# Two-block transformer kernel: the low score products read the 64 rows that hold data instead of 128 rows with zeros

## The chip, the cores and the metric

The kernel runs on one core of one Trainium2 chip. The metric is the device time of one execution in microseconds (us), the median of repeated runs. Beside it stands one profiled execution, from which all durations of single instructions come. The engines are named as in the profile: PE is TensorE (PEld its weight loads), DVE is VectorE, ACT is ScalarE, POOL is GpSimd, SP the queue that issues most of the DMAs.

## The reference, cut to what matters

Two model blocks run one after the other on 512 tokens of width 1024, in float32. The first block has a retention mixer (8 heads of 64), an RWKV mixer, cross attention over 256 memory tokens and an MLP. The second has grouped-query attention (8 query heads, 2 key heads of 64), a gated spatial MLP and a merge of both. The change touches only two products: the retention scores and the attention scores.

```python
def retention_chunkwise(q, k, v):
    ...
    s = jnp.einsum('bnihd,bnjhd->bnhij', qc, kc) * dmask[None, None]
    intra = jnp.einsum('bnhij,bnjhe->bnihe', s, vc)
    ...

def block_attention(q, k, v):
    ...
    def one_block(q_blk):
        s = jnp.einsum('bhgqd,bhkd->bhgqk', q_blk, kt).astype(jnp.float32) * scale
        p = jax.nn.softmax(s, axis=-1).astype(vt.dtype)
        return jnp.einsum('bhgqk,bhkd->bhgqd', p, vt)
```

The kernel computes retention without chunks, over all 512 tokens at once with the decay as a mask.

## The kernel before

**Slabs.** All weights are cut into 189 slabs of 128 rows by 1024 numbers. For each slab a DMA brings the raw weights (`w_raw`, four buffers), ScalarE rounds them to a high part (`w_hi`, line 378, format float32r), GpSimd subtracts to get the low part (`w_lo`, line 313), and TensorE makes 24 matmuls of 512 columns: high by high, high by low, low by high (lines 1329 to 1331, eight times). VectorE takes the result out of the bank (line 791 and others). The inputs too are split in a high and a low part. Three products in the fast format replace one exact float32 product.

**Order.** Each engine has its own program, written out by hand in the order of the slabs, and semaphores hold them together. Between two slabs TensorE gets small pieces of other work: `scores(h)` and `ret_out(f)` of the retention after the slabs `S_RET` to `S_RET + 7`, and `scores2(i)`, `transposes2(i-1)` and `out2(n)` of the second block's attention after the slabs from `S_ATTN` on.

**Scores of the retention.** A head has 64 features. The product of a head's queries and keys would need high by high, low by high and high by low. The kernel stacks the keys' high part (64 rows) and low part (64 rows) in one operand of 128 rows, `k_stack`, and the queries' high part twice in `q_twice`. One matmul, 128 rows deep, then gives two of the three products (line 1363). The third is key high by query low: line 1364 uses the same 128 rows of `k_stack` with `q_low`, which holds the queries' low part in the 64 rows over the keys' high part and zeros in the other 64. There are two buffers of each, by the parity of the head: even heads have their data in rows 0 to 63, odd heads in rows 64 to 127. A head takes four such pairs, for 512, 384, 256 and 128 queries (the causal half). VectorE multiplies them by the decay (`masked_scores`), and `ret_out` uses them.

**Scores of the second block** (`scores2`, lines 1809 and 1810) are built the same way: `q_stack` has high and low part of the queries and is the stationary operand, `k_twice` the keys' high part twice, `k_low` the keys' low part with zeros in the other half. A call makes two pairs of 512 columns for 128 queries each; 16 calls make all heads. VectorE and ScalarE take the softmax, `transposes2` turns the result one slab later.

**Where the parts are made.** VectorE clears the halves of `q_low` at its start (line 828) and of `k_low` just before it fills them (line 1187), in `head_lo`. `ret_lo` and `head_lo` subtract the high part from the value; for the keys of the retention and the queries of the second block the result goes to `qk_lo` or `qk2_lo`, in place over `qk` and `qk2`. ScalarE's queue then copies between the row halves by DMA (`ret_stack`, `head_stack`).

Of the kernel before, what the change touches and what calls it, by code (L numbers as in the profile page):

```python
# [12 lines left out]
P = 128  # L13
T = 512
# [3 lines left out]
HD = 64  # L18
# [5 lines left out]
NF = 4  # L24
# [45 lines left out]
def hybrid_blocks(nc, ins, out):  # L70
    F32, F32R = mybir.dt.float32, mybir.dt.float32r
# [6 lines left out]
    with ctx:  # L78
        sems = {}

        def S(name):

            if name not in sems:
                sems[name] = ctx.enter_context(nc.semaphore(name))
            return sems[name]
# [5 lines left out]
        def at(name, kib, shape, dtype=F32):  # L91
            return nc.alloc_sbuf_tensor_at(name, shape, dtype, offset=base + int(kib * 1024))
# [3 lines left out]
        psum = [ctx.enter_context(nc.psum_tensor(f"bank{i}", [P, 512], F32)) for i in range(8)]  # L96
# [43 lines left out]
        qk = at("qk", 110, [P, 8, T])  # L140
# [10 lines left out]
        q_twice = [at("q_twice0", 134, [P, NF, T], F32R), at("q_twice1", 192, [P, NF, T], F32R)]  # L151
        k_stack = [at("k_stack0", 168, [P, NF, T], F32R), at("k_stack1", 184, [P, NF, T], F32R)]
        qk_lo = at("qk_lo", 110, [P, 8, T], F32R)
        q_low = [at("q_low0", 176, [P, NF, T], F32R), at("q_low1", 160, [P, NF, T], F32R)]
        s_ret = at("s_ret", 52, [P, 2, 1280])
        kx = at("kx", 152, [P, NF, T])
        rx = at("rx", 160, [P, NF, T])
# [75 lines left out]
        qk2 = at("qk2", 52, [P, 5, T])  # L233
# [2 lines left out]
        q_stack = [b_hi, b_lo]  # L236
        k_twice = [at("k_twice0", 40, [P, T], F32R), at("k_twice1", 48, [P, T], F32R)]
        qk2_lo = at("qk2_lo", 52, [P, 5, T], F32R)
        k_low = [at("k_low0", 188, [P, T], F32R), at("k_low1", 184, [P, T], F32R)]
        tmp2 = at("tmp2", 42, [P, 2, T])  # L240
        vv = at("vv", 94, [P, TT, 512])
        u2 = at("u2", 102, [P, NF, T])
# [529 lines left out]
        def _(dve):  # L772
            marks, last = {}, []

            def D(name, n=1):

                marks[name] = marks.get(name, 0) + n
                last[:] = [name, marks[name]]
                return S(name)
# [6 lines left out]
            def step(ins):  # L786
                return ins.then_inc(D("dve_step"), 1)

            def tt(o, a, b, op):
                hold()  # L790
                return nc.vector.tensor_tensor(o, a, b, op)  # L791
# [32 lines left out]

            step(nc.vector.memset(sc[:, :, NCH - 1:NCH], 1.0))
            step(nc.vector.memset(shift[:, :, 0:1], 0.0))
            for k in range(2):
                step(nc.vector.memset(q_low[k][HD - HD * k:P - HD * k, :, :].bitcast(F32), 0.0))
            dve.wait_ge(S("first_loaded"), 32)

            ka = par["k_a"][0]
# [24 lines left out]
            def ret_lo(j):  # L856

                for k in range(2):
                    r = slice(HD * k, HD * k + HD)
                    dve.wait_ge(S("q_hi_ready"), 2 * j + k + 1)  # L860
                    high = q_twice[k][r, j, :] if j < NF else k_stack[k][r, j - NF, :]
                    low_part = q_low[k][r, j, :] if j < NF else qk_lo[r, j, :]
                    tt(low_part, qk[r, j, :], high.bitcast(F32), ALU.subtract).then_inc(D("q_lo_ready"), 1)

            def masked_scores(h):

# [41 lines left out]
            for s in range(S_MK):  # L908
# [31 lines left out]
                else:  # L940

                    j = s - S_WA
# [3 lines left out]
                    dst, f = mixed[j]  # L946
# [26 lines left out]
                if s >= S_RG:  # L973
                    f = s - S_RG
# [11 lines left out]
            for g in range(2):  # L986
# [40 lines left out]
                for i in range(2):  # L1027
                    f = 2 * g + i
                    dve.wait_ge(S("qt_done"), f + 1)
                    tt(QT[:, i, :], psum[1 + 2 * i][:], rx[:, f, :], ALU.add).then_inc(D("qt_ready"), 1)  # L1030
                for i in range(2):
                    f = 2 * g + i
# [88 lines left out]
            for s in range(S_XQ, S_XO):  # L1121
                dve.wait_ge(S("slab_done"), s + 1)
                stt(xq[:, s - S_XQ, :], psum[s % 2][:], 256.0 ** -0.5, rstd[:], ALU.mult, ALU.mult).then_inc(D("tile_taken"), 1)
                if (s - S_XQ) % 2 == 1:
                    h = (s - S_XQ) // 2
# [53 lines left out]
            def head_lo(f):  # L1179

                for k in range(2):
                    r = slice(HD * k, HD * k + HD)
                    dve.wait_ge(S("q_hi_ready"), 16 + 2 * f + k + 1)
                    high = k_twice[k][r] if f == 4 else q_stack[k][r, f, :]
                    low_part = k_low[k][r, :] if f == 4 else qk2_lo[r, f, :]
                    if f == 4:
                        step(nc.vector.memset(k_low[k][HD - HD * k:P - HD * k, :].bitcast(F32), 0.0))
                    tt(low_part, qk2[r, f, :], high.bitcast(F32), ALU.subtract).then_inc(D("q_lo_ready"), 1)

            def gated_mlp(f):  # L1190

# [23 lines left out]
            for s in range(S_VIN, S_PROJ):  # L1215
# [55 lines left out]
                if S_GB < s <= S_MERGE:  # L1271
                    f = s - S_GB - 1
# [35 lines left out]
        def _(pe):  # L1308
# [46 lines left out]
            def scores(h):  # L1355
                f, b = h // 2, HD * (h % 2)
                if h >= 1:
                    pe.wait_ge(S("s_ret_ready"), 4 * h)
                for j in range(TT):
                    w = T - P * j  # L1360
                    o = psum[(2, 3, 4, 3)[j]][:, (384 if j == 3 else 0):(384 if j == 3 else 0) + w]
                    keys = k_stack[h % 2][:, f, j * P:(j + 1) * P]
                    mm(o, keys, q_twice[h % 2][:, f, j * P:T], start=True, stop=False)
                    last = mm(o, keys, q_low[h % 2][:, f, j * P:T], start=False, stop=True)
                last.then_inc(S("s_ret_done"), 1)

            def ret_out(f):
# [434 lines left out]
            def scores2(i):  # L1802
                f, b, t0 = i // 4, HD * (i % 2), 2 * ((i // 2) % 2)
                for k in range(2):
                    if i >= 1:
                        pe.wait_ge(S("exp2_ready"), 2 * (i - 1) + k + 1)
                    c = slice((t0 + k) * P, (t0 + k + 1) * P)
                    q = q_stack[i % 2][:, f, c]
                    mm(psum[2 + k][:], q, k_twice[i % 2][:], start=True, stop=False)
                    mm(psum[2 + k][:], q, k_low[i % 2][:], start=False, stop=True).then_inc(S("s2_done"), 1)  # L1810

            def transposes2(i):
                pe.wait_ge(S("p2_ready"), 2 * i + 2)
# [217 lines left out]
```

## Time and profile before

| | us |
|---|---|
| median of 3 runs | 1391.75 (1391.7 to 1394.24) |
| profiled execution, whole | 1391.75 |
| its span on the core | 1389.9 |
| matmuls in flight (PE) | 1339.4 (96%) |
| weight loads (PEld) | 1076.6 (77%) |
| VectorE busy | 763.3 (55%) |
| ScalarE busy | 553.9 (40%) |
| GpSimd busy | 542.4 (39%) |

The span is the time from the first to the last instruction in the trace; the whole execution has 1.85 us around it. Matmuls overlap: a matmul of 512 columns is recorded with 389 ns, but in a slab they start 0.23 us apart, so the starts, not the durations, tell what a matmul costs. Each matmul has a weight load (LDWEIGHTS) of its own, which in a steady stream is issued while the matmul before it runs. In the rows of PE and PEld "128*128 128x512" is rows by columns of the stationary operand, then rows by columns of the moving one; 64*128 is a product 64 rows deep.

### The profile page before, as it was taken

Reading aid. Unit: us, or ns where it says so; the run is one execution under the profiler, and the core shown is the slowest. Engines: PE = TensorE matmul, PEld = TensorE weight load, DVE = VectorE, ACT = ScalarE, POOL = GpSimd, SP = SyncE. Lnnn points to the kernel's source line nnn. Section 1 sums busy time; section 2 is a strip of 40 time slices with the busy share of each in tenths; the row PEclk is TensorE's granted clock in tenths of the full one; section 3 lists DMA queues with packets and bytes.
Section 4 is the critical chain, followed back from the end, with each engine's and each line's share of the span. In section 5 each row is a group of like instructions: output and inputs, shape, how many; then the busy total and the mean of one; then the engine's idle time right before and its main releaser. Section 6 shows DMA issues by size and latency. Waiting matters only on the chain.

```text
span 1389.9 us, 18934 instructions
## 1 busy us (share of the span) xinstructions
PE 1339.4 (96%) x7324; PEld 1076.6 (77%) x7324; DVE 763.3 (55%) x903; ACT 553.9 (40%) x750; POOL 542.4 (39%) x253
## 2 busy tenths in 40 slices
PE   6999999799999999999999999999999999999995
PEld 4777758599997787778888888888876687777874
DVE  7887747965663864233623415235458856443733
ACT  5332244223244334344322213223533448887242
POOL 5343224510203764227444444444734332322453
PEclk9999999999999999999999999999999999999998
DMA  6562112000003532112233332332342231212321
GB/s 234 155 199 74 61 46 61 31 2 10 24 2 122 153 104 80 58 58 95 91 101 97 92 105 91 99 98 91 106 132 89 84 105 62 61 61 65 102 91 61
DMA packets 35091, 120.05 MB, mean 86 GB/s; under 512 B 4544, under 2 KB 4672, under 8 KB 34624
## 3 DMA queue, kind: packets, MB, share of 16 engines
q1 hardware_dynamic: 29808, 106.04, 24.2%
q10 hardware_dynamic: 5200, 12.85, 3.0%
q8 instruction: 58, 0.95, 0.3%
q14 instruction: 25, 0.20, 0.0%
HBM read 111.27 MB, written 2.10 MB: 82 GB/s over the span
## 4 chain that ended last, share of the span: by engine, by line
PE 78%; DVE 15%; ACT 3%; issue 1%; ACTq 1%; DMA 1%; POOL 0%; DVEq 0%; SPq 0%
PE bank L1329 18%; PE bank L1331 18%; PE bank L1330 18%; PE bank L1520 6%; DVE y_mid L791 2%; DVE tmp L791 1%; PE bank L1728 1%; PE bank L1350 1%; PE bank L1601 1%; PE bank L1744 1%; PE bank L1352 1%; PE bank L1351 1%; DVE kx L791 1%; PE bank L1833 1%; DVE qk L791 1%
## 5 line engine op out<-in xcount | busy, mean ns | idle before, releaser
L313 POOL TENSOR_TENSOR w_lo<-w_raw,w_hi 128x1024 fp32r<-128x1024 f32 x145 | 355.4, 2452 | 534.4 <-ACT w_hi L378 534.4
L378 ACT ACTIVATE w_hi<-w_raw 128x1024 fp32r<-128x1024 f32 x145 | 153.8, 1060 | 337.4 <-PE bank L1331 215.0
L1329 PE MATMUL bank<-a_hi,w_hi 128*128 128x512 f32 x584 | 235.3, 403 | 15.3 <-DVE a_lo L799 13.1
L1331 PE MATMUL bank<-a_hi,w_lo 128*128 128x512 f32 x616 | 241.1, 391 | 0.0
L1330 PE MATMUL bank<-a_lo,w_hi 128*128 128x512 f32 x584 | 228.5, 391 | 0.0
L1331 PE MATMUL bank<-b_hi,w_lo 128*128 128x512 f32 x384 | 149.5, 389 | 0.0
L1329 PEld LDWEIGHTS bank<-a_hi,w_hi 128*128 128x128 f32 x584 | 110.0, 188 | 49.9 <-issue 17.3
L791 DVE TENSOR_TENSOR x_res<-bank,x_res 128x512 f32<-128x512 f32 x56 | 38.7, 692 | 177.5 <-PE bank L1331 177.2
L1331 PEld LDWEIGHTS bank<-a_hi,w_lo 128*128 128x128 f32 x616 | 116.2, 189 | 24.9
L313 POOL TENSOR_TENSOR w_lo<-w_raw,w_hi_mlp 128x1024 fp32r<-128x1024 f32 x36 | 87.3, 2425 | 107.5 <-ACT w_hi_mlp L378 107.5
L1330 PEld LDWEIGHTS bank<-a_lo,w_hi 128*128 128x128 f32 x584 | 110.4, 189 | 21.6 <-issue 0.7
L1329 PE MATMUL bank<-b_hi,w_hi 128*128 128x512 f32 x256 | 101.5, 396 | 0.0
L1330 PE MATMUL bank<-b_lo,w_hi 128*128 128x512 f32 x256 | 99.6, 389 | 0.0
L1331 PE MATMUL bank<-m_hi,w_lo 128*128 128x512 f32 x256 | 99.6, 389 | 0.0
L1331 PEld LDWEIGHTS bank<-b_hi,w_lo 128*128 128x128 f32 x384 | 72.1, 188 | 15.1
L378 ACT ACTIVATE w_hi_mlp<-w_raw 128x1024 fp32r<-128x1024 f32 x36 | 38.2, 1061 | 68.2 <-DMA w_raw<-in_weights 67.7
L378 ACT ACT_TABLE_LOAD x48 | 61.6, 1283 | 8.1 <-DVE qk L791 1.6
L378 ACT ACTIVATE m_hi<-m_mid 128x512 fp32r<-128x512 f32 x32 | 20.2, 632 | 98.6 <-DVE m_mid L799 98.6
L1330 PEld LDWEIGHTS bank<-b_lo,w_hi 128*128 128x128 f32 x256 | 48.1, 188 | 10.8 <-issue 1.0
L1329 PEld LDWEIGHTS bank<-b_hi,w_hi 128*128 128x128 f32 x256 | 48.1, 188 | 10.8 <-issue 1.0
L1331 PEld LDWEIGHTS bank<-m_hi,w_lo 128*128 128x128 f32 x256 | 48.1, 188 | 10.0
L791 DVE TENSOR_TENSOR m_mid<-bank,rstd 128x512 f32<-128x512 f32 x32 | 22.1, 692 | 57.7 <-PE bank L1331 57.5
(380 smaller groups left out, 2608.7 us busy)
## 6 DMA issues: line engine op xcount, KB each, us to landing
w_raw<-in_weights SPq DMA_DIRECT2D x189, 512.0 KB, 3.5
x_in<-in_x SPq DMA_DIRECT2D x4, 512.0 KB, 6.5
rot<-qk ACTq DMA_DIRECT2D x32, 64.0 KB, 2.2
decay<-in_decay ACTq DMA_DIRECT2D x1, 2048.0 KB, 10.9
x_res<-in_x ACTq DMA_DIRECT2D x4, 512.0 KB, 6.2
out_fm<-x_res SPq DMA_DIRECT2D x8, 256.0 KB, 2.1
consts<-in_consts SPq DMA_DIRECT2D x1, 1465.0 KB, 12.6
q_twice<-q_twice ACTq DMA_DIRECT2D x8, 128.0 KB, 3.6
```

The lines of the kernel that those rows point to most:

```text
L313: nc.gpsimd.tensor_tensor(o, a, b, op).then_inc(S(name), 1)
L378: return nc.scalar.activation(o, a, f, **kw)
L791: return nc.vector.tensor_tensor(o, a, b, op)
L1329: mm(o, high[:, w], hi[:, kc, :], start=kc == first, stop=False)
L1330: mm(o, high[:, w], lo[:, kc, :], start=False, stop=False)
L1331: done = mm(o, w_lo[:, s % 4, w], hi[:, kc, :], start=False, stop=kc == last)
L1350: mm(o, hi[:, kc, c], high[:, w], start=kc == 0, stop=False)
L1351: mm(o, lo[:, kc, c], high[:, w], start=False, stop=False)
L1352: last = mm(o, hi[:, kc, c], w_lo[:, s % 4, w], start=False, stop=kc == KC - 1)
L1520: last = mm(o[:, t * w:(t + 1) * w], lhsT[:, c], rhs[:, t * w:(t + 1) * w], start=True, stop=True)
L1601: last = nc.tensor.transpose(psum[2 * j][:, c], X[:, j, c], C("ident"))
L1728: last = mm(o, xq[:, 2 * h + d, t * P:(t + 1) * P], mem_k[:, 2 * h + d, :], start=d == 0, stop=d == 1)
```

## The change

The zero-padded buffers `q_low` and `k_low` are taken out with their four memsets. The low parts of the retention's queries and of the second block's keys are written in place like the others, to `qk_lo` and `qk2_lo`. The second matmul of each pair reads only the 64 rows of both operands that hold data (rows `b` to `b + 63`, `b` is 0 or 64 by the head's parity). The sums are the same; the order of all other instructions, the semaphores and the DMAs are unchanged.

```diff
@@ memory plan
-        q_low = [at("q_low0", 176, [P, NF, T], F32R), at("q_low1", 160, [P, NF, T], F32R)]
-        k_low = [at("k_low0", 188, [P, T], F32R), at("k_low1", 184, [P, T], F32R)]
@@ VectorE, start
-            for k in range(2):
-                step(nc.vector.memset(q_low[k][HD - HD * k:P - HD * k, :, :].bitcast(F32), 0.0))
@@ VectorE, ret_lo
-                    low_part = q_low[k][r, j, :] if j < NF else qk_lo[r, j, :]
-                    tt(low_part, qk[r, j, :], high.bitcast(F32), ALU.subtract).then_inc(D("q_lo_ready"), 1)
+                    tt(qk_lo[r, j, :], qk[r, j, :], high.bitcast(F32), ALU.subtract).then_inc(D("q_lo_ready"), 1)
@@ VectorE, head_lo
-                    low_part = k_low[k][r, :] if f == 4 else qk2_lo[r, f, :]
-                    if f == 4:
-                        step(nc.vector.memset(k_low[k][HD - HD * k:P - HD * k, :].bitcast(F32), 0.0))
-                    tt(low_part, qk2[r, f, :], high.bitcast(F32), ALU.subtract).then_inc(D("q_lo_ready"), 1)
+                    tt(qk2_lo[r, f, :], qk2[r, f, :], high.bitcast(F32), ALU.subtract).then_inc(D("q_lo_ready"), 1)
@@ TensorE, scores
                     mm(o, keys, q_twice[h % 2][:, f, j * P:T], start=True, stop=False)
-                    last = mm(o, keys, q_low[h % 2][:, f, j * P:T], start=False, stop=True)
+                    last = mm(o, keys[b:b + HD], qk_lo[b:b + HD, f, j * P:T], start=False, stop=True)
@@ TensorE, scores2
                     mm(psum[2 + k][:], q, k_twice[i % 2][:], start=True, stop=False)
-                    mm(psum[2 + k][:], q, k_low[i % 2][:], start=False, stop=True).then_inc(S("s2_done"), 1)
+                    mm(psum[2 + k][:], q[b:b + HD], qk2_lo[b:b + HD, 4, :], start=False, stop=True).then_inc(S("s2_done"), 1)
```

## Rows read from the trace of the kernel before

**Rows 1.** the page, part 1: busy us, share of the span, instructions.

```profile
PE 1339.4 (96%) x7324; PEld 1076.6 (77%) x7324; DVE 763.3 (55%) x903; ACT 553.9 (40%) x750; POOL 542.4 (39%) x253
```

**Rows 2.** the page, part 4: chain that ended last, shares by engine.

```profile
PE 78%; DVE 15%; ACT 3%; issue 1%; ACTq 1%; DMA 1%; POOL 0%; DVEq 0%; SPq 0%
```

**Rows 3.** busy time in windows: us, PE, PEld, DVE, ACT, POOL, PEclk, DMA, GB/s.

```profile
90.00:160.00 70.00, 69.52 (x344) 53.71 (x344) 55.55 (x66) 16.86 (x18) 22.97 (x10) 1.00 0.24 75
700.00:800.00 100.00, 100.00 (x442) 82.82 (x442) 33.48 (x37) 24.79 (x27) 44.95 (x19) 1.00 0.31 97
1134.00:1170.00 36.00, 35.71 (x206) 27.32 (x204) 24.99 (x38) 28.12 (x41) 9.60 (x4) 1.00 0.20 61
1170.00:1264.00 94.00, 93.49 (x502) 73.91 (x502) 42.59 (x78) 83.14 (x117) 26.77 (x12) 1.00 0.22 67
```

**Rows 4.** waits of PE, 90:160 and 1130:1182: us in total, times, longest us.

```profile
PE bank L1363 <- DVE s_ret L791: 0.5, 1, 0.5
...
PE bank L1818 <- DVE p L795: 0.7, 2, 0.5
```

**Rows 5.** timeline of PE: start us, us, line, matmul; 128 to 64 rows.

```profile
167.52 0.39 PE L1331 MATMUL bank<-a_hi,w_lo 128*128 128x512 f32 x1
167.84 0.69 PE L1384 MATMUL bank<-lora,low 64*128 64x512 f32 x1
167.84 0.69 PE L1387 MATMUL bank<-low,lora 64*128 64x512 f32 x1
168.37 0.59 PE L1384 MATMUL bank<-lora,low 64*128 64x512 f32 x1
...
169.23 0.59 PE L1384 MATMUL bank<-lora,low 64*128 64x512 f32 x1
```

**Rows 6.** timeline of PE, 128 and 32 rows in turn, from 176 us.

```profile
176.28 1.12 PE L1391 MATMUL bank<-low,g_up 32*128 32x512 f32 x2
177.33 1.13 PE L1390 MATMUL bank<-low,g_up 128*128 128x512 f32 x2
```

**Rows 7.** timeline of PEld (weight loads), 16 to 128 rows, at 215 us.

```profile
215.52 0.19 PEld L1329 LDWEIGHTS bank<-a_hi,w_hi 128*128 128x128 f32 x1 [0.36 <-issue]
215.63 0.19 PEld L1330 LDWEIGHTS bank<-a_lo,w_hi 128*128 128x128 f32 x1
```

**Rows 8.** timeline of PE, 16 to 128 rows, at 215 us.

```profile
215.20 0.39 PE L1405 MATMUL bank<-kg_lo,spread_r 16*128 16x512 f32 x1
215.53 0.50 PE L1329 MATMUL bank<-a_hi,w_hi 128*128 128x512 f32 x1
215.86 0.39 PE L1330 MATMUL bank<-a_lo,w_hi 128*128 128x512 f32 x1
```

**Rows 9.** timeline of PE, second retention head, first score to second slab matmul.

```profile
103.06 0.50 PE L1363 MATMUL bank<-q_twice,k_stack 128*128 128x512 f32 x1 [0.48 <-DVE s_ret L791]
...
104.67 0.39 PE L1330 MATMUL bank<-a_lo,w_hi 128*128 128x512 f32 x1
```

**Rows 10.** timeline of DVE, first head's scores.

```profile
100.94 2.07 DVE L791 TENSOR_TENSOR s_ret<-bank,decay 128x512 f32<-128x512 f32 x4
```

**Rows 11.** timeline of PE, one call of the second block's scores.

```profile
1178.97 0.50 PE L1809 MATMUL bank<-k_twice,b_lo 128*128 128x512 f32 x1
...
1180.00 1.04 PE L1818 MATMUL bank<-consts,p 128*128 128x128 f32 x8
```

**Rows 12.** timeline of PE, two scores with a gap.

```profile
1168.82 0.40 PE L1810 MATMUL bank<-k_low,b_hi 128*128 128x512 f32 x1
1169.35 0.50 PE L1809 MATMUL bank<-k_twice,b_hi 128*128 128x512 f32 x1
```

**Rows 13.** the tiles q_low and k_low, memsets: ns min/median/max, first and last start.

```profile
L828 DVE MEMSET q_low<- x2: 1765/1765/1765, 1.4 to 3.6; 64x2048 f32 x2
...
L1187 DVE MEMSET k_low<- x2: 485/485/485, 1118.8 to 1121.0; 64x512 f32 x2
```

**Rows 14.** timeline of DVE at the start.

```profile
8.30 12.95 DVE L799 SCALAR_TENSOR_TENSOR a_lo<-x_in,params,a_hi 128x512 fp32r<-128x512 f32 x8 [2.61 <-ACT a_hi L378]
```

## The prediction, made before the changed kernel ran

> **What bounds the kernel now.** I read the busy shares first. TensorE has a matmul in flight for 96% of the span [rows 1]. The chain that ended last, followed back, is 78% matmuls and 15% VectorE [rows 2]. So in most places a microsecond added to TensorE's stream is a microsecond of the result. The change touches two stretches only, so next I read the windows around them [rows 3]: 90 to 160 us (the retention scores), and 1134 to 1264 us (the attention scores of the second block). TensorE is busy 69.52 of 70 us in the first, 35.71 of 36 in the first part of the second, 93.49 of 94 in the rest, and its granted clock is 1.00 (2.4 GHz) in all of them. The stretch 700 to 800 us gives the pace of an undisturbed stream: 442 matmuls of 512 columns in 100 us, 0.226 us each, in which every weight load lies beside the matmul before it. Who makes TensorE wait in the two stretches is in the list of waits [rows 4]: 0.5 us for the first scores' mask, and 0.7 us for the softmax. There is almost nothing to hide behind.
>
> **What the change does to each engine.** Every score is a sum of two matmuls into one bank: the stacked high and low parts (128 rows deep), then the low part of the other operand. Before, that second matmul is also 128 rows deep, half of them zeros; after, it takes the 64 rows that hold data. The order of work, the waits and the DMAs stay as they are. Three things remain to price: (a) the second matmul itself, (b) what stands around it, (c) the removed memsets.
>
> (a) The number of columns streamed is unchanged (512, 384, 256 and 128 for a retention head, 512 in the second block), and the program already has 64-row matmuls of 512 columns: 0.43 us a step for a four-byte product, 168.37 to 169.23 us in two steps [rows 5]; the 128-row product of that kind fits the same pace (below, rows 6). Fewer rows buy no streaming time. Gain: 0.
>
> (b) The depth of the matmuls now alternates, 128, 64, 128, 64. What a change of depth costs stands three times in the trace.
> - 128 to 64 rows [rows 5]: the last slab matmul starts at 167.52, the first 64-row one at 167.84, the next at 168.37, that is 0.85 us for two steps that take 0.23 + 0.43 = 0.66 us when nothing changes: 0.19 us extra.
> - 16 to 128 rows, in the same number format as the scores [rows 8]: 215.20, 215.53, 215.86, that is 0.66 us for two steps of 0.226: 0.21 us extra. The weight load shows why [rows 7]. It has sat idle for 0.36 us and begins at 215.52, 0.32 us after the last shallow matmul began: 0.21 us of streaming and 0.11 us more. Only after a further 0.11 us can the matmul stream. So the array is first emptied, and then the load stands in the open.
> - 128 and 32 rows in turn, into one bank, as here [rows 6]: a group of two starts 1.05 us after the one before, against 0.86 us: 0.19 us a change.
>
> I take 0.20 us for a change in either direction, with 0.18 and 0.21 as ends. The two matmuls recorded at 167.84 at once, on rows 0 to 63 and 64 to 127, show that a 64-row product really is placed on half of the array, so that it has a depth of its own [rows 5].
>
> The Trainium skill's "TensorEngine Tiling (Array Packing)", section Key Properties, says that a change of tiling mode (not of tile) drains the array. With the drain alone, 0.11 us by the same rows, the sum would be 128 x 0.11 less 1.5 hidden, 12.6 us. The trace agrees that there is a drain and shows the open weight load on top of it [rows 7].
>
> Count of changes. A retention head has four pairs (j from 0 to 3 in the function for the scores), each going into 64 rows and out again (the last one out into the slab): 8 changes, for 8 heads 64. In the second block each of 16 calls makes two pairs, the last one out into the transposes: 4 changes, 64 in all.
>
> *Retention.* Here the narrow products were already held back by their weight loads, so I build the head anew. Before: 103.06 to 104.67 is first score matmul to second slab matmul, 1.61 us; less one slab step (0.23) and the first open load (0.11): 1.27 us [rows 9]. After: each of the eight takes its columns at 2.4 GHz plus 0.21 us (empty and load, 0.11 and about 0.10 of rows 7 and 8): 0.43, 0.37, 0.32 and 0.27 us, twice, is 2.78 us. Growth 1.5 us a head, 12.0 us for eight. Part of the first head's is hidden: VectorE takes up its scores only at 100.94, with no idle time ahead of them in the row, so it was still at another task [rows 10], and TensorE then waits 0.5 us for them, until 103.06 [rows 4]. That wait goes: 11.5 us stay (10.3 at 0.18 us a change, 12 at 0.21).
>
> *Second block.* One call takes 1.03 us from the first score matmul to the first transpose [rows 11], and four changes add 0.80 us: 16 x 0.80 = 12.8 us. The first calls run in the stage where a chain of ScalarE and VectorE is as long as TensorE's work: TensorE waits 0.7 us for the softmax there [rows 4], and two score matmuls that would follow each other at 0.23 us start at 1168.82 and 1169.35 [rows 12], 0.3 us more. These 1.0 us go: 11.8 us stay (10.5 at 0.18, 12.4 at 0.21). I don't expect more to be hidden, since TensorE is busy 35.71 of 36 us there [rows 3]. Nor do I expect a new wait: with TensorE later by 0.8 us a call, softmax, gates and weight splits all have more room.
>
> (c) The memsets. The two of 1.8 us at the start have begun by 3.6 and ended by 5.4 us [rows 13]; VectorE's first step on the input begins at 8.30, after 2.61 us idle, and was released by ScalarE's a_hi, not by them [rows 14]: 0. If that cover were gone they would be worth 3.5 us at most. The two of 0.49 us lie at 1118.8 and 1121.0 [rows 13], more than 12 us before the scores that read them, while TensorE streams slabs without waiting: 0, at most 1 us.
>
> **Sum.** 11.5 + 11.8 = 23.3 us. The profiled execution took 1391.75 us with a span of 1389.9 us, and its whole time is also the median of the runs shown, so 1391.75 + 23.3 = 1415.0 us. With the ends of the price: 10.3 + 10.5 = 20.8 us and 12 + 12.4 = 24.4 us, so 1412.6 to 1416.2 us. If all of the first four calls' growth were hidden (3.2 us instead of 1.0) it would be 1412.8 us.
>
> **Rivals.**
> - *No price: the load slips in beside the matmul.* If the 64-row weights are loaded while the 128-row matmul streams, as every load between equal depths is (a pair is 0.23 + 0.23 us now), each pair keeps its time and the change is worth nothing: 1391.75 us, or up to 2 us less if a memset had mattered after all. This is the case on the other side, and it decides at a price under 0.02 us a change (128 x 0.02 = 2.8 us, the 0.2% that a measurement can tell). For it: none of the three places is a 64-row product in the scores' own format, and the two loads of a pair hold the same rows of the same operand. Against it: the 16-row product is in that format, the other has the 64 rows, and both pay. 7%.
>   The Trainium skill's "TensorE: Matmul & The Clock Gate", Step-by-step, has weight loads pulled ahead when they go to the background buffer, which would give this time. The trace agrees for equal depths only: before a change of depth the load idles [rows 7].
> - *Half the price.* Emptying is needed in one direction, or the load is hidden but not the drain: 0.10 us a change. Retention: 8 x 0.7 - 0.5 = 5 us, second block 6.4 - 1 = 5.4 us, so 1402 us. For it: the scores' loads are small and of one operand. Against it: rows 5 show the way in at full price, rows 8 the way out, rows 6 both. 7%.
> - *More than the price.* The delayed scores push something of VectorE or ScalarE behind (ScalarE is busy 83 of 94 us in the second stretch, rows 3), or a change between full and half inside one bank costs 0.25 us: 128 x 0.05 = 6.4 us more, 1421 us. Against it: all engines get more time between their tasks, not less. 6%.
>
> **How the numbers follow.** Forecast 80%, the rivals 7, 7 and 6%. The forecast's own range is 1412 to 1417 us. The 8 times in 10 are nearly used up by it, but its mechanism is read from other shapes than the ones that will run, and the runs of before spread by 2.5 us; I take 1406 to 1420 us. A measurement of this kernel tells 0.2% (2.8 us) from no change. Slower holds the forecast, half price and more: 93%. Same: 6%. Faster: 1%.
>
> **What would show it.** In the profile of the changed kernel: (1) the second matmul of each pair is recorded with 64 rows, and its duration, 0.39 us for 512 columns, does not fall; (2) in a pair the starts stand 0.43 us apart and not 0.23, with the weight load idle about 0.3 us before each; (3) a head goes from 1.27 to about 2.8 us and a call of the second block from 1.03 to 1.83; (4) the wait of 0.5 us at the second head and the two for the softmax are gone; (5) the slabs after 160 us stand about 11.5 us later, and from there to 1134 us nothing more is added; (6) granted clock still 1.00 in both stretches. Starts 0.23 us apart in the pairs would prove me wrong, and so would a delay after the retention stage much under 11 us.

## The result, and the profile after

| | before | changed |
|---|---|---|
| median of 4 runs, us | 1392.15 (1391.7 to 1394.24) | 1417.02 (1414.18 to 1420.9) |
| profiled execution: span, us | 1389.9 | 1415.5 |
| matmuls in flight (PE), us | 1339.4 | 1366.5 |
| VectorE busy, us | 763.3 | 755.5 |

The changed kernel takes 1.0173 times as long, with a 95% interval of 1.0151 to 1.0195: about 25 us more. It was forecast at 1415.0 us, with a range of 1406 to 1420 us.

The same two lines of the page as [rows 1] and [rows 2]: the busy times, and the shares of the chain that ended last.

```profile
PE 1366.5 (97%) x7324; PEld 1083.1 (77%) x7324; DVE 755.5 (53%) x899; ACT 553.7 (39%) x750; POOL 541.5 (38%) x253
...
PE 81%; DVE 14%; ACT 2%; issue 1%; ACTq 1%; DMA 1%; POOL 0%; DVEq 0%; SPq 0%
```

TensorE's share of the chain went from 78 to 81%. The same number of matmuls (7324) is in flight for 27.1 us longer, and VectorE lost four instructions of 903.

The second retention head in the timeline of PE, from its first score matmul to the second slab matmul behind it (start, duration in flight, line, matmul; 64\*128 is a stationary operand of 64 rows). It answers to [rows 9].

```profile
105.36 0.39 PE L1355 MATMUL bank<-q_twice,k_stack 128*128 128x512 f32 x1
105.68 0.49 PE L1356 MATMUL bank<-qk_lo,k_stack 64*128 64x512 f32 x1
106.10 0.45 PE L1355 MATMUL bank<-q_twice,k_stack 128*128 128x384 f32 x1
106.48 0.44 PE L1356 MATMUL bank<-qk_lo,k_stack 64*128 64x384 f32 x1
...
107.74 0.32 PE L1356 MATMUL bank<-qk_lo,k_stack 64*128 64x128 f32 x1
107.99 0.50 PE L1321 MATMUL bank<-a_hi,w_hi 128*128 128x512 f32 x1
108.33 0.39 PE L1322 MATMUL bank<-a_lo,w_hi 128*128 128x512 f32 x1
```

103.06 to 104.67 us before (1.61 us) has become 105.36 to 108.33 us (2.97 us). The starts show where it went: from the first 64-row product on, 512 columns are followed by the next start after 0.42 us, 384 columns after 0.37 to 0.38, 128 columns after 0.25. The weight loads (PEld) of the same head tell why:

```profile
105.68 0.18 PEld L1356 LDWEIGHTS bank<-qk_lo,k_stack 64*128 64x128 f32 x1 [0.35 <-issue]
106.10 0.19 PEld L1355 LDWEIGHTS bank<-q_twice,k_stack 128*128 128x128 f32 x1 [0.24 <-issue]
106.48 0.18 PEld L1356 LDWEIGHTS bank<-qk_lo,k_stack 64*128 64x128 f32 x1 [0.19 <-issue]
```

Each load waits "0.35 <-issue", "0.24", "0.19": nothing that the profile shows holds it, and it begins at the start of its own matmul's record and not beside the matmul before.

One call of the second block's scores, in the timeline of PE, which answers to [rows 11]:

```profile
1196.37 0.50 PE L1801 MATMUL bank<-k_twice,b_lo 128*128 128x512 f32 x1
1196.80 0.50 PE L1802 MATMUL bank<-qk_lo,b_lo 64*128 64x512 f32 x1
1197.23 0.49 PE L1801 MATMUL bank<-k_twice,b_lo 128*128 128x512 f32 x1
1197.65 0.49 PE L1802 MATMUL bank<-qk_lo,b_lo 64*128 64x512 f32 x1
1198.08 1.09 PE L1810 MATMUL bank<-consts,p 128*128 128x128 f32 x8
```

From the first score matmul to the first transpose 1.03 us have become 1.71 us, four steps of 0.43 us (before, one of 0.34 and three of 0.23). The transposes behind take 0.84 us to the next slab instead of 0.80, and a whole call grows by 0.74 us in the lags below.

The windows of the changed kernel, columns as in [rows 3]:

```profile
95.00:98.30 3.30, 2.81 (x10) 1.51 (x9) 3.17 (x3) 1.06 (x1) 2.06 (x1) 0.97 0.55 164
98.30:101.40 3.10, 3.10 (x8) 2.44 (x8) 2.83 (x4) 0.00 (x0) 0.39 (x1) 0.50 0.00 0
...
105.00:172.00 67.00, 67.00 (x283) 45.23 (x283) 44.05 (x51) 14.71 (x16) 17.51 (x8) 1.00 0.19 57
...
1184.00:1280.00 96.00, 96.00 (x467) 69.29 (x466) 38.62 (x71) 78.04 (x112) 23.93 (x11) 1.00 0.19 61
```

TensorE is never idle in the second block now (96.00 of 96 us). But between 98.3 and 101.4 us the granted clock is 0.50, that is 1.2 GHz. I had not forecast that. A slab matmul then starts every 0.43 us instead of every 0.23:

```profile
98.26 0.79 PE L1321 MATMUL bank<-a_hi,w_hi 128*128 128x512 f32 x1
98.86 0.63 PE L1322 MATMUL bank<-a_lo,w_hi 128*128 128x512 f32 x1
99.28 0.63 PE L1323 MATMUL bank<-a_hi,w_lo 128*128 128x512 f32 x1
...
101.42 0.44 PE L1322 MATMUL bank<-a_lo,w_hi 128*128 128x512 f32 x1
101.70 0.39 PE L1323 MATMUL bank<-a_hi,w_lo 128*128 128x512 f32 x1
101.92 0.40 PE L1321 MATMUL bank<-a_hi,w_hi 128*128 128x512 f32 x1
```

Ahead of that, at the first head, this execution has something else that the one before has not: TensorE idles for 0.49 us (it is busy for 2.81 of the 3.30 us up to 98.3), and nothing that the profile shows holds it.

```profile
94.63 0.39 PE L1323 MATMUL bank<-a_hi,w_lo 128*128 128x512 f32 x1
95.50 0.47 PE L1355 MATMUL bank<-q_twice,k_stack 128*128 128x512 f32 x1 [0.49 <-issue]
```

**Where the time went.** Both traces have the same slab matmuls in the same order, so the start of the n-th slab matmul in one can be set against the start of the n-th in the other. The difference is the lag of the changed kernel:

| at (us in the kernel before) | lag, us | what lies between |
|---|---|---|
| 90.1 | -0.7 | start |
| 152.3, behind the last retention head | 12.5 | +13.2 in eight heads, 1.48 each from the third on |
| 449.7 | 12.4 | nothing |
| 453.9 to 461.7 | 13.9 | +1.5 |
| 487.7 | 15.3 | +1.4 |
| 489.6 to 1134 | 15.2 | nothing |
| 1263.8, behind the last attention call | 25.5 | +10.3 in 16 calls, 0.74 each from the sixth on |
| last slab | 25.5 | nothing |

The lag of 25.5 us is the difference of the spans (25.6 us). Between 449.7 and 487.7 us nothing was changed. The changed kernel's trace has two stretches at 1.2 GHz there, one for each step of the lag (first two lines, columns as above). In the kernel before, the window that answers to them has 1.00 (third line).

```profile
463.30:466.60 3.30, 3.30 (x18) 3.08 (x16) 0.00 (x0) 1.69 (x2) 2.76 (x2) 0.50 0.00 0
494.10:497.40 3.30, 3.30 (x10) 2.54 (x9) 3.19 (x2) 1.06 (x1) 3.30 (x2) 0.50 0.02 9
```

```profile
448.00:503.00 55.00, 52.39 (x271) 43.72 (x272) 44.64 (x40) 21.90 (x26) 36.84 (x15) 1.00 0.46 143
```

These 2.8 us can't be counted as the price of the 64-row products. Of the twelve profiled executions in this document, ten have at least one such stretch between 448 and 525 us. One of them is E5's (a kernel described below, which costs no time and has no 64-row score at all). Its lag grows by 1.5 us around 451 us:

```profile
450.20:453.60 3.40, 3.40 (x20) 3.33 (x18) 0.00 (x0) 1.69 (x2) 2.92 (x2) 0.58 0.01 2
```

The execution of the kernel before that was profiled (1391.75 us) is one of the two without it, and so lags against it come out larger than differences of medians.

### The profile page after: what moved, and what is told of

Its sections match the earlier page's. It is cut to its first block, busy times and chain, and to the rows that moved or that the text cites. A ratio compares the mean times of both kernels' runs of the same rounds, so it can differ in the third digit from the quotient of the medians.

```text
span 1415.5 us, 18932 instructions
## 1 busy us (share of the span) xinstructions
PE 1366.5 (97%) x7324; PEld 1083.1 (77%) x7324; DVE 755.5 (53%) x899; ACT 553.7 (39%) x750; POOL 541.5 (38%) x253
## 4 chain that ended last, share of the span: by engine, by line
PE 81%; DVE 14%; ACT 2%; issue 1%; ACTq 1%; DMA 1%; POOL 0%; DVEq 0%; SPq 0%
PE bank L1321 19%; PE bank L1322 18%; PE bank L1323 18%; PE bank L1512 6%; DVE y_mid L789 2%; PE bank L1810 1%; PE bank L1825 1%; PE bank L1342 1%; PE bank L1720 1%; PE bank L1343 1%; PE bank L1344 1%; PE bank L1736 1%; PE bank L1593 1%; PE bank L1802 1%; DVE kx L789 1%
## 5 line engine op out<-in xcount | busy, mean ns | idle before, releaser
L1323 PEld LDWEIGHTS bank<-a_hi,w_lo 128*128 128x128 f32 x616 | 116.6, 189 | 25.2
L1321 PEld LDWEIGHTS bank<-b_hi,w_hi 128*128 128x128 f32 x256 | 48.1, 188 | 10.9 <-issue 1.0
```

The costliest lines, as they stand in the source:

```text
L1321: mm(o, high[:, w], hi[:, kc, :], start=kc == first, stop=False)
L1323: done = mm(o, w_lo[:, s % 4, w], hi[:, kc, :], start=False, stop=kc == last)
```

## The experiments

Four theories about the 25 us were put against each other. Theory A: every change of depth, from matmuls on 128 rows to matmuls on 64 rows or back, costs TensorE about 0.19 us, since the array is emptied and the next weight load stands in the open. The other three: lost clock is the main part (B), or 64-row matmuls or columns cost more by themselves (C), or any unequal depth costs (D). Each kernel ran together with the kernel before on one chip; the ratio is to those runs.

### E1 and E2: one half of the change each

E1 is the kernel before with the retention's part only, E2 with the second block's part only.

```diff
 E1  scores(h)
-                    last = mm(o, keys, q_low[h % 2][:, f, j * P:T], start=False, stop=True)
+                    last = mm(o, keys[b:b + HD], qk_lo[b:b + HD, f, j * P:T], start=False, stop=True)
 E2  scores2(i)
-                    mm(psum[2 + k][:], q, k_low[i % 2][:], start=False, stop=True).then_inc(S("s2_done"), 1)
+                    mm(psum[2 + k][:], q[b:b + HD], qk2_lo[b:b + HD, 4, :], start=False, stop=True).then_inc(S("s2_done"), 1)
```

> Only the retention scores take 64 rows; the second block stays padded. Theory A (each change of depth on TensorE costs about 0.19 us, because the array is emptied and the next weight load stands in the open): 64 changes, 1.48 us a head as in the profile of the changed kernel, less 0.5 us hidden at the first head, +11.3 us; with up to 2 us more where the clock falls after a head: 1403 to 1406 us. Rival B (most of the 25 us is lost clock, in stretches that only happen when both parts are changed): +5 to +8 us, 1397 to 1400 us. Under A the profile shows eight heads of 2.75 us each.

> Only the second block's attention scores take 64 rows; the retention stays padded. Theory A (0.185 us a change of depth, 64 changes, 0.74 us a call, some 1.6 us of it hidden under the chain of ScalarE and VectorE in the first calls): +10.2 us, 1402 us, and no half clock between 90 and 160 us. Rival B (lost clock makes up the rest of the 25 us): +12 us or more. If A holds for both parts, this one and the retention alone add up to 21 to 24 us, and what is left to the full change's 25 us is clock.

Measured: E1 1403.51 us (1402.1 to 1409.72, 6 runs), ratio 1.0089 (1.0070 to 1.0108); E2 1402.3 us (1401.11 to 1403.04, 5 runs), ratio 1.0065 (1.0052 to 1.0078). The kernel before had 1393.31 us beside them. In its trace E1 gains 10.9 us of lag over the eight heads, again 1.48 us a head from the third on, with the granted clock at 1.00:

```profile
90.00:172.00 82.00, 82.00 (x349) 56.12 (x350) 56.60 (x65) 17.28 (x19) 24.48 (x10) 1.00 0.22 68
```

E2 gains 10.3 us of lag over the 16 calls, exactly as the full change does there. So the prices of theory A hold for each part alone, and B is out as the main cause. The medians add up to 10.2 + 9.0 = 19.2 us, less than the 21 to 24 us expected, and the full change shows 25: 4 to 6 us are neither part's own price. (Over all 27 executions that were timed, the changed kernel's median is 1416.6 us, 23.3 us above the 1393.31 us of these runs.) Two of E1's six runs, at 1409.4 and 1409.7 us, had a mean clock of 0.983 and 0.984, the others 0.988 to 0.992; E2's five have 0.987 to 0.992.

### E3: the same matmuls, grouped by depth

```diff
-                for j in range(TT):
-                    ...
-                    mm(o, keys, q_twice[h % 2][:, f, j * P:T], start=True, stop=False)
-                    last = mm(o, keys[b:b + HD], qk_lo[b:b + HD, f, j * P:T], start=False, stop=True)
+                for low in (False, True):
+                    for j in range(TT):
+                        ...                                  # bank 2 + j, the fourth product in bank 5
+                        if low:
+                            last = mm(o, keys[b:b + HD], qk_lo[b:b + HD, f, j * P:T], start=False, stop=True)
+                        else:
+                            mm(o, keys, q_twice[h % 2][:, f, j * P:T], start=True, stop=False)
```

VectorE reads the fourth product from its new bank. In `scores2` the two 64-row products likewise come after both 128-row ones.

> The changed kernel with the same matmuls in another order: a head makes its four 128-row products first and then its four 64-row ones (the fourth pair goes to a free bank), a call of the second block its two 128-row ones and then its two 64-row ones. Number of 64-row matmuls and of their columns unchanged; changes of depth fall from 128 to 48 (16 + 32). Theory A (the price is per change): retention 8 x 0.4 - 0.5 = 2.7 us, second block 16 x 0.37 - 1.2 = 4.7 us, together +7 us, 1399 to 1400 us. Rival C (the price is per 64-row matmul, whatever stands beside it): as the changed kernel, 1415 to 1417 us.

Measured: 1399.03 us (1396.74 to 1400.98, 5 runs), ratio 1.0043 (1.0030 to 1.0056). All 64-row matmuls and all their columns are still there, and 18 of the 25 us are gone. The price is not the 64-row product's own: C is out. The timeline of PE shows a call of the second block, the pairs now two and two:

```profile
1181.13 0.73 PE L1804 MATMUL bank<-k_twice,b_lo 128*128 128x512 f32 x2
1181.79 0.73 PE L1807 MATMUL bank<-qk_lo,b_lo 64*128 64x512 f32 x2
1182.45 1.09 PE L1815 MATMUL bank<-consts,p 128*128 128x128 f32 x8
```

The call grows by 0.37 us over the kernel before for two changes, 0.185 us each, and the head by 0.29 us. (Two changes should cost 0.37 us there too. I put the rest down to the narrow products, which stood waiting for their loads before; that is not tested.)

### E4: the changes without the 64-row columns

```diff
                     mm(o, keys, q_twice[h % 2][:, f, j * P:T], start=True, stop=False)
+                    mm(psum[5][:, 0:16], keys[b:b + HD], q_twice[h % 2][b:b + HD, f, 0:16], start=True, stop=True)
                     last = mm(o, keys, q_low[h % 2][:, f, j * P:T], start=False, stop=True)
```

> The kernel before, padded, with one extra 64-row matmul of 16 columns into an unused bank between the two products of each retention pair (its result is never read). 64 changes of depth as in the retention of the changed kernel, but hardly any 64-row column. Theory A (per change, emptying and open load): 8 x (8 x 0.19 + 4 x 0.03) less 0.5, about +12 us, 1403 to 1406 us. Rival C (64-row columns are what costs): 32 x 0.03, +1 us, 1393 us. On the clock: if half-rate stretches come from an array that is empty for much of the scores, they show here too after a head; if they come from half of the rows being unused, they don't.

Measured: 1404.42 us (1402.12 to 1404.69, 5 runs), ratio 1.0077 (1.0064 to 1.0090). Sixteen columns between two padded products cost as much as the change's 64-row products, 1.57 us a head:

```profile
105.12 0.27 PE L1364 MATMUL bank<-q_twice,k_stack 64*128 64x16 f32 x1
105.33 0.44 PE L1365 MATMUL bank<-q_low,k_stack 128*128 128x384 f32 x1
105.61 0.28 PE L1363 MATMUL bank<-q_twice,k_stack 128*128 128x256 f32 x1
```

The clock stayed at 1.00 in this stretch, and fell behind the first head in the changed kernel's profile. These two profiles do not tell what lets it fall; E7 and E8 were made for that.

### E5: 96 rows

```diff
-                    last = mm(o, keys, q_low[h % 2][:, f, j * P:T], start=False, stop=True)
+                    n = 96 if h % 2 == 0 else P
+                    last = mm(o, keys[0:n], q_low[h % 2][0:n, f, j * P:T], start=False, stop=True)
```

The same for the even calls of `scores2`.

> The kernel before, padded, but the second product of the even heads (retention) and of the even calls (second block) reads rows 0 to 95 instead of 0 to 127: 64 data rows and 32 of the zeros. Theory A (the price belongs to a change of the way the array is divided, and 96 rows still need the whole array): no change, 1392 to 1394 us, pairs 0.23 us apart. Rival D (any unequal depth of neighbouring matmuls costs): half of the changes of the changed kernel, +11 us, 1404 us.

Measured: 1393.19 us against 1393.52 us, ratio 0.9999 (0.9990 to 1.0009). In the trace:

```profile
95.21 0.47 PE L1363 MATMUL bank<-q_twice,k_stack 128*128 128x512 f32 x1
95.52 0.40 PE L1365 MATMUL bank<-q_low,k_stack 96*128 96x512 f32 x1
95.76 0.34 PE L1363 MATMUL bank<-q_twice,k_stack 128*128 128x384 f32 x1
95.94 0.34 PE L1365 MATMUL bank<-q_low,k_stack 96*128 96x384 f32 x1
```

The 96-row product of 512 columns is followed after 0.24 us and the pair of 384 columns takes 0.18 us a step, as in the kernel before. It is not unequal depth that costs, so D is out. It is crossing from matmuls that need the whole array to such as fit half of it or less (64, 32, 16, 10 rows).

### E7 and E8: what lets the clock fall

```diff
                 last.then_inc(S("s_ret_done"), 1)
 E7
+                for n in range(16 if h < RH - 1 else 0):
+                    mm(psum[5][:], k_stack[h % 2][0:HD, f, 0:P], q_twice[h % 2][0:HD, f, :], start=True, stop=True)
 E8
+                for n in range(16 if h < RH - 1 else 0):
+                    r = slice(0, HD if n % 2 == 0 else P)
+                    mm(psum[5][:, 0:16], k_stack[h % 2][r, f, 0:P], q_twice[h % 2][r, f, 0:16], start=True, stop=True)
```

> The kernel before with 16 extra 64-row matmuls of 512 columns in a row after each of the first seven heads (unused bank, rows 0 to 63, results never read): 3.6 us of dense streaming through half of the array. Time +7 x (16 x 0.227 + 0.3) = +27 us at full clock. If using half of the rows is what lets the clock fall, stretches at 1.2 GHz show between 100 and 190 us, each costing 1 to 2 us more; if an empty array does it, the clock stays 1.00 there.

> The kernel before with 16 extra matmuls of 16 columns after each of the first seven heads, 64 and 128 rows deep in turn (unused bank, results never read): 3.4 us in which the array is loaded and emptied but hardly streams. Time +7 x (16 x 0.21 + 0.1) = +24 us at full clock. If an array that stands empty for most of the time is what lets the clock fall, stretches at 1.2 GHz show after the heads; if unused rows do it, the clock stays 1.00.

Measured, one run each: E7 1420.9 us (+27 us, as computed for full clock), E8 1433.95 us (+40 us, 16 more than computed). The windows of E7 and, below it, of E8:

```profile
90.00:190.00 100.00, 99.78 (x467) 75.53 (x466) 57.55 (x67) 17.23 (x20) 24.68 (x10) 1.00 0.18 56
```

```profile
90.00:190.00 100.00, 99.81 (x407) 80.00 (x406) 46.27 (x54) 14.20 (x16) 19.56 (x8) 0.81 0.14 45
```

With half of the rows at work in dense streaming the granted clock stays at 1.00. With matmuls issued just as steadily (TensorE counts as 99.81 us busy), but seven insertions in which the array is loaded and emptied and hardly streams, it is 0.81 in the mean, and at each of the seven insertions there is a stretch at 1.2 GHz. The first one in E8's timeline, 4.19 us of the small matmuls (the clock falls at 98.0 us, before they end) and then slab matmuls 0.43 us apart:

```profile
96.39 4.19 PE L1368 MATMUL bank<-q_twice,k_stack 64*128 64x16 f32 x16
100.43 0.78 PE L1329 MATMUL bank<-a_hi,w_hi 128*128 128x512 f32 x1
101.00 0.63 PE L1330 MATMUL bank<-a_lo,w_hi 128*128 128x512 f32 x1
101.43 0.63 PE L1331 MATMUL bank<-a_hi,w_lo 128*128 128x512 f32 x1
```

E8's insertions differ from E7's in two things, 16 columns instead of 512 and the changes of depth, and no run separates them. The changed kernel's heads resemble E8's insertions in part: the array is emptied and loaded anew between their matmuls, which stream more columns. That this is why the clock falls behind them is an argument, not shown; E1's and E4's heads, in their profiles, don't have it.

### E10: the memsets put back

The changed kernel, with the four memsets and their two pairs of buffers as they were; nothing reads them.

> The changed kernel with the four memsets put back where they stood (nothing reads what they clear). If they were covered, as the prediction says: as the changed kernel, 1413 us at a mean clock of 0.99 and 1416 to 1417 us in the median. Rival: they stood on VectorE's chain and the change saved up to 3 us by dropping them: 1418 to 1420 us.

Measured: 1416.61 us (1413.25 to 1418.84, 5 runs), ratio to before 1.0161 (1.0146 to 1.0176), where the changed kernel had 1.0173 (1.0151 to 1.0195). The memsets were covered. Its lags agree: 16.8 us at 487.7 us and still 16.8 at 1130, with the two memsets of 1118 to 1121 us between; and at 25.2 us, behind the two at the start, 0.0 as in the changed kernel. Its profile again had stretches at half clock behind retention heads, at 136 and 156 us this time, behind the fifth and the seventh head and not behind the first; the mean over the retention is 0.96:

```profile
90.00:172.00 82.00, 82.00 (x331) 57.00 (x329) 53.13 (x62) 15.78 (x17) 22.14 (x9) 0.96 0.20 62
```

### E6 and E9: the change turned round

If shallow products among deep ones cost, then the shallow ones that the kernel before already has should be padded up. E6 does this for the spreads of the norms (8, 10 and 16 rows) and the second part of the output gates (32 rows).

```diff
-                mm(psum[6 + f % 2][:], g_up[0:32, 1, f * P:(f + 1) * P], low[0:32, 2, :], start=False, stop=True)
+                mm(psum[6 + f % 2][:], g_up[:, 1, f * P:(f + 1) * P], low[:, 2, :], start=False, stop=True)
-                spread_parts(psum[6 + f % 2][:], k + f, kg_hi[0:16, :], kg_lo[0:16, :]).then_inc(S(name), 1)
+                spread_parts(psum[6 + f % 2][:], k + f, kg_hi[:], kg_lo[:]).then_inc(S(name), 1)
```

and the same for `hrn` and `rn2`; VectorE clears the six tiles first, two of which have a new place in memory.

> The opposite of the change, applied to the kernel before: products that are 8, 10, 16 or 32 rows deep (spreading of the norms, second part of the output gates) read all 128 rows, the rest zeros. VectorE clears the six operand tiles first, 0.5 us each; the gates' operands hold zeros already. By count this takes away 34 changes of depth: 8 at the gates, 12 at the spreads of the first stage, 4 at the RWKV norm, 10 at the ropes. Theory A: 34 x 0.19 = 6.5 us less, of which some 2 us are lost where TensorE waits for VectorE anyway: 1387 to 1389 us. Rival: these changes are hidden behind waits and the memsets lengthen VectorE's chain: 1392 to 1395 us.

Measured: 1390.16 us (1388.39 to 1392.54, 12 runs) against 1393.52 us, ratio 0.9978 (0.9968 to 0.9988). Faster, though 1 us short of what theory A gave. By the lags it wins 2.7 us up to 262 us, of which 1.4 us are gone again by 600 us, and 0.42 us at each of the later ropes; it loses 1.3 us at 1053 us, where VectorE has two memsets more ahead of a tile that TensorE waits for, and 1.5 us at 1122 us. Both are in the waits of PE between 1020 and 1130 us (total, times, longest):

```profile
PE bank L1338 <- DVE qk L791: 2.0, 2, 1.2
PE bank L1338 <- DVE ga L791: 1.5, 1, 1.5
```

The second wait for qk, 1.2 us, is the one that the memsets make. The last lag is 0.0 us: the two profiled executions took the same time (1391.70 and 1391.75 us), and the gain of 3.4 us stands in the medians of 12 and 23 runs only. So the lags say where E6 wins and loses, and the medians how much.

```diff
 E9, on top of E6
+            for a in (rn2_hi, rn2_lo):
+                hold()
+                step(nc.vector.memset(a[:].bitcast(F32), 0.0))
             dve.wait_ge(S("column_done"), 2 + 1)
 ...
-                last = mm(psum[5][:, 2 * t:2 * t + 2], rstd[0:1, t * P:(t + 1) * P], C("ones", 0, 2)[0:1, :],
+                last = mm(psum[5][:, 2 * t:2 * t + 2], rstd[:, t * P:(t + 1) * P], C("ident", 0, 2),
```

The clears now stand ahead of the wait for the column. The other two groups of one-row products are changed in the same way.

> The padded kernel of the run before (shallow products 128 rows deep), with two things mended. The two clears for the ropes' spreads move to a place where VectorE is idle (5.8 us before the column of the second norm), into a free tile; in the profile their old place had cost 1.3 us. And the three groups of one-row products that turn a norm into a column (12 matmuls) read 128 rows too, against a column of the identity: 6 changes of depth less. Theory A: 1.3 us and 6 x 0.19 = 1.1 us less than the padded kernel, 1387.5 to 1389 us. Rival: VectorE bounds the ropes' stretch, so what TensorE saves there comes back as a wait for VectorE: 1389.5 to 1391 us.

Measured: 1388.31 us (1387.4 to 1389.5, 5 runs) against 1392.31 us, ratio 0.9965 (0.9952 to 0.9979). This is the fastest version here. Its output gates in the timeline of PE, which answer to [rows 6], now follow each other at 0.86 us where it was 1.05:

```profile
174.40 1.02 PE L1399 MATMUL bank<-low,g_up 128*128 128x512 f32 x2
175.25 1.02 PE L1400 MATMUL bank<-low,g_up 128*128 128x512 f32 x2
```

The wait of 1.2 us is gone. What remains is the loss at 1122 us (waits of PE in the same window):

```profile
PE bank L1338 <- DVE ga L791: 1.5, 1, 1.5
PE bank L1338 <- DVE qk L791: 0.8, 1, 0.8
```

The kernel before has only the second of these two waits there, 0.8 us. TensorE arrives there earlier than it did, VectorE doesn't, and so 1.5 us of the gain that the ropes had brought are given back. I did not pursue that.

## Why the prediction was right, and where its steps were off

- *Gain of the 64-row product itself: 0.* Right. E3 has all of them and 18 us less. The recorded duration did change, contrary to point (1): 0.49 us instead of 0.39. A load in the open fits that: the padded kernel's record is 0.50 us too where the load stands in the open [rows 11]. The Trainium skill's "TensorE: Matmul & The Clock Gate" says, in its section "Why this matters for your kernels", that a single product 32 rows deep takes the time of one 128 deep, and that the gain of small depth lies in running several at once; the trace of E3 agrees, in which two 64-row products of 512 columns in a row take 0.66 us, as the two of 128 rows before them do.
- *Price of a change: 0.20 us (0.18 to 0.21).* It is the number of changes that costs (E3 and E4), as forecast, and the size was a little high: 0.74 us for four changes in a call, 0.185 us each, in the full change and in E2, and 0.37 us for two in E3.
- *Retention: 12.0 us, 0.5 hidden.* Built anew at 1.5 us a head, measured 1.48 us from the third on (the second, shown above, 1.36), some 11.8 us in all. Hidden were 1.0 us (E1's lag grows by 10.9), not 0.5: the idle gap was only part of the slack, and the open load after the gap, 0.11 us, and the slower start of the head before it belonged to it too. That last part is argued from the rows, not tested. The forecast's ends for this part, 10.3 and 12 us, don't come out of its own working: 11.5 us is already the sum at 0.21 us a change, and at 0.18 it gives 9.7 us. The range was wide enough for this to change nothing.
- *Second block: 12.8 us, 1.0 hidden.* 11.8 us, of which 1.5 us hidden, 10.3 us left, in the full change and in E2. More is hidden than the idle time of TensorE shows.
- *Memsets: 0.* Right, by E10.
- *Granted clock 1.00 in both stretches, and nothing added between them.* This was the step that failed, in the retention and between the two; the second block kept 1.00. In the retention the profiled run lost 2.3 us more than E1 (13.2 against 10.9 us). Some 1.5 us of this came in the stretch at 1.2 GHz behind the first head, and 0.8 us ahead of it, at the gap of 0.49 us before the first score matmul. And between 449.7 and 487.7 us it lost 2.8 us, in two stretches at 1.2 GHz; E5 has one of these too, so they aren't the price of this change. Over the 27 executions of the changed kernel that were timed, the time goes with the mean clock: 1413.1 to 1414.7 us for those at 0.990 or 0.991, 1418.2 to 1423.0 us for the seven at 0.985 or less. The price of the changes alone makes 1392.15 + 21.2 = 1413.4 us. Mean clocks of 0.985 and less came with score products of alternating depth in the retention: seven of the 27 here, two of E1's six, two of E10's five (and E8's one run), and none of the 43 executions of the kernel before that ran beside E1 to E10, nor any of E2 to E6 and E9. E4's five have the alternation and don't show it either. So in these runs the low clock goes with this kind of work, though not always.
- *The sum.* 23.3 us were forecast and 25 measured. The steps of theory A were 2 us too high together (21.2 us by the lags: 10.9 + 10.3), and the clock, which was not in the sum, put 0 to 9 us on top, 3 to 4 in the median. That 1415.0 lies so near to 1417.0 owes something to these two cancelling.
- *The rivals.* "No price" fell by the 0.43 us steps. "Half the price" fell with them. "More than the price" named work pushed late and a dearer change as its causes; neither showed, but its direction, time beyond the changes themselves, did come true, for which the mean clocks speak.

The trace of before suggests how the price is made up: 0.11 us of draining, and the rest for the load in the open [rows 7]; the loads of the second head, shown above, now stand in the open at every change. The Trainium skill's "TensorEngine Tiling (Array Packing)", section Key Properties, says that changing the tiling mode drains the array, and the trace agrees, with the load's 0.1 us on top. The section When to Use Tiling of the same page of the Trainium skill has row tiling for 64 rows and fewer; E5 agrees, with 96 rows at no price (ratio 0.9999).

What stays open: why the clock fell behind the first head in one profile and not in E1's, which has the same code there. The gap of 0.49 us before that head is not needed for it: E10's profile has the clock fall behind two heads and no gap (TensorE is busy for 82.00 of 82 us). E8 shows one kind of work at which it falls each time, E7 one at which it doesn't; which run of the changed kernel will have it, none of these kernels tells. The 2.8 us between 449.7 and 487.7 us are put down to the clock by the windows alone, and what brings those stretches is not known.

## What to carry to other kernels

A product over 64 rows among products over 128 costs 0.19 us each time the depth crosses between the two, which is nearly a whole matmul of 512 columns (0.23 us); leave it padded with zeros, or group the shallow ones together, unless several of them can run at once on different rows, which no run here tried for the scores. Where a stream of deep matmuls already has shallow ones in it, look for operands that are zero or can be cleared outside the busy stretch, and read all 128 rows: here that gave 4 us (E9). What such a change costs is seen in the starts, never in the busy share, which stays at 96 to 97%.

## What the runs showed of the hardware that I had not expected

- 96 rows cost nothing beside 128 (0.9999), while 64, 32 and 16 do.
- A steady flow of matmuls doesn't hold the clock. In E8 TensorE counts as busy for 99.81 of 100 us and has a granted clock of 0.81, with 16 matmuls of 16 columns in alternating depth after each head; in E7, with 16 of 512 columns on half of the rows, it is 1.00.
- Two memsets, 1.0 us together on an engine that is busy for 55% of the span, made TensorE wait 1.2 us in E6. E9, which moves them ahead of a wait of VectorE, has not got it.
